# Blocks of the modulation are added up in one bank, with one copy and one turn per group of blocks

## The edit

Blocks are put into groups: layer 0's blocks 0 to 3, layer 0's blocks 4 to 11, and layer 1's blocks 0 to 11 (`MOD_GROUPS`). All blocks of a group are added up in one bank, each in rows of its own: `condT` now has 54 columns for each slice, of which only columns 22 and 23 are not zero, and the block in place p of its group uses the 32 columns from 22 - 2p on. So its two rows come out as rows 2p and 2p + 1 of each strip, and the other rows get zeros added. Only the group's first unit starts the sum, and only its last one ends it. ScalarE copies the bank once for a group, and there is one turn (four matmuls) for a group, whose moving operand has two columns for each block. TensorE's waits on `mod_row` stand only before the three turns. The turn of the first group comes after block 3; that of the second after the scores of heads 0 and 1, ahead of the values; that of the third after head 23, as the last turn before. `fold` is made on the chip from the identity (24 columns), and `beforeb` from two other constants, so the load of the constants has 128 columns less.

```diff
-CST_W = dict(ident=128, ones=128, tri=128, mask=7 * 128, before=128, lower=64, iota=T,
-             slot=1, eps=2, pick=31, l2=2, fold=2)
+CST_W = dict(ident=128, ones=128, tri=128, mask=7 * 128, lower=64, iota=T,
+             slot=1, eps=2, pick=31, l2=2, fold=2, before=128)
...
+CST_ON_CHIP = CST["before"][0]
...
+MOD_GROUPS = [(0, 0, MOD_FIRST), (0, MOD_FIRST, MOD_B - MOD_FIRST), (1, 0, MOD_B)]
+
+
+def group_of(l, b):
+    return 2 if l else int(b >= MOD_FIRST)
...
-    condT = sb("condT", [128, KC, 32])
+    condT = sb("condT", [128, KC, 54])
+    fold = sb("fold", [128, 24])
...
                 b, q = n // 2, n % 2
+                b0, nb = MOD_GROUPS[group_of(l, b)][1:3]
+                p = b - b0
                 wait_unit(pe, ("mod", l, n, 0))
                 for k in range(4):
-                    last = mm(ps[bank][32 * k:32 * k + 32, :], condT[:, 4 * q + k, :],
-                              unit(("mod", l, n, 0))[:, k * 512:(k + 1) * 512], start=(q == 0), stop=(q == 1),
-                              tile_position=(0, 32 * k))
+                    last = mm(ps[bank][32 * k:32 * k + 32, :], condT[:, 4 * q + k, 22 - 2 * p:54 - 2 * p],
+                              unit(("mod", l, n, 0))[:, k * 512:(k + 1) * 512], start=(p == 0 and q == 0),
+                              stop=(p == nb - 1 and q == 1), tile_position=(0, 32 * k))
                 last.then_inc(sem["w_used"], 1)
 
-            def mod_turn(l, b, bank):
-
-                pe.wait_ge(sem["mod_row"], MOD_B * l + b + 1)
+            def mod_turn(g, bank):
+
+                l, b0, nb = MOD_GROUPS[g]
+                if g == 0:
+                    pe.wait_ge(sem["fold"], 1)
+                pe.wait_ge(sem["mod_row"], g + 1)
+                out = ps[bank][:, 8 * b0:8 * (b0 + nb)].rearrange("p (b q g) -> p q b g", b=nb, q=4)
                 for q in range(4):
-                    last = mm(ps[bank][:, (4 * b + q) * 2:(4 * b + q) * 2 + 2], modrow[:, b % 2, q * 128:(q + 1) * 128],
-                              C("fold"), start=True, stop=True)
+                    last = mm(out[:, q, :, :], modrow[:, g % 2, q * 128:(q + 1) * 128], fold[:, 0:2 * nb],
+                              start=True, stop=True)
                 last.then_inc(sem["mod_t"], 1)
...
             for b in range(MOD_FIRST):
-                if b >= 2:
-                    pe.wait_ge(sem["mod_row"], b - 1)
-                mod_unit(0, 2 * b, b % 2)
-                mod_unit(0, 2 * b + 1, b % 2)
+                mod_unit(0, 2 * b, 0)
+                mod_unit(0, 2 * b + 1, 0)
                 if b == 1:
                     pe.wait_ge(sem["ld_rest"], 32)
                     sum_squares(0)
-                if b:
-                    mod_turn(0, b - 1, 2)
-            mod_turn(0, MOD_FIRST - 1, 2)
+            mod_turn(0, 2)
 
             def mod0(n):
 
                 b = MOD_FIRST + n
-                pe.wait_ge(sem["mod_row"], b - 1)
-                mod_unit(0, 2 * b, 4 + b % 2)
-                mod_unit(0, 2 * b + 1, 4 + b % 2)
-                if n:
-                    mod_turn(0, b - 1, 7)
+                mod_unit(0, 2 * b, 4)
+                mod_unit(0, 2 * b + 1, 4)
...
             project("in", 0, 16, 0, h, "proj_ev", 0, mod0, gate)
-            mod_turn(0, MOD_B - 1, 7)
...
             scores(0)
             scores(1)
+            mod_turn(1, 3)
...
             def mod1(u):
 
-                if u >= 2 and u % 2 == 0:
-                    pe.wait_ge(sem["mod_row"], MOD_B + u // 2)
-                mod_unit(1, u, 3 if u < MOD_AHEAD else 6)
-                if u >= 2 and u % 2 == 0:
-                    mod_turn(1, u // 2 - 1, 7)
+                mod_unit(1, u, 7)
...
-                if n == 1:
-                    pe.wait_ge(sem["mod_row"], MOD_B + 1)
...
-            mod_turn(1, MOD_B - 1, 7)
+            mod_turn(2, 7)
...
-            L(A(condT[:, :, 0:2], M("cond").rearrange("p (k g) -> p k g", g=2), ACT.Silu), "cond")
+            L(A(condT[:, :, 22:24], M("cond").rearrange("p (k g) -> p k g", g=2), ACT.Silu), "cond")
...
-            def mod_rows(l, b, bank):
-                act.wait_ge(sem["w_used"], MOD_U * l + 2 * (b + 1))
-                if b >= 2:
-                    act.wait_ge(sem["mod_t"], MOD_B * l + b - 1)
-                A(modrow[:, b % 2, :], ps[bank][:, :], ACT.Copy).then_inc(sem["mod_row"], 1)
-
-            for b in range(MOD_FIRST):
-                mod_rows(0, b, b % 2)
-                if b == 0:
-                    norm_root(0)
+            def mod_rows(g, bank):
+                l, b0, nb = MOD_GROUPS[g]
+                act.wait_ge(sem["w_used"], MOD_U * l + 2 * (b0 + nb))
+                if g >= 2:
+                    act.wait_ge(sem["mod_t"], g - 1)
+                A(modrow[:, g % 2, :], ps[bank][:, :], ACT.Copy).then_inc(sem["mod_row"], 1)
+
+            norm_root(0)
+            mod_rows(0, 0)
...
-                if i % 2:
-                    mod_rows(0, MOD_FIRST + i // 2, 4 + (MOD_FIRST + i // 2) % 2)
+            mod_rows(1, 4)
...
-            for b in range(MOD_AHEAD // 2):
-                mod_rows(1, b, 3)
...
-                if n % 2 and n + MOD_AHEAD < MOD_U:
-                    mod_rows(1, (n + MOD_AHEAD) // 2, 6)
+                if n + MOD_AHEAD == MOD_U:
+                    mod_rows(2, 7)
...
-            L(V.tensor_copy(beforeb[:, :], C("before")))
+            L(tt(beforeb[:, :], C("tri"), ident, ALU.subtract))
+            L(V.reduce_sum(fold[:, :], ident.rearrange("p (k j) -> p j k", k=4)[:, 0:24, :], AX.X), "fold")
```

More of the change, by code:

```diff
@@ L155 @@
 SLOT, NTH, BEFORE = slots_of(UNITS)
-SEMS = """ld_small ld_rest ld_att ld_state st_mix st_small st_out w_used mod_row mod_t cond lamn lame lam sq ss rms hs h
+SEMS = """ld_small ld_rest ld_att ld_state st_mix st_small st_out w_used mod_row mod_t fold cond lamn lame lam sq ss rms hs h
  proj_ps proj_ev v_ps v_ev v_ev0 pad conv hst gate_ps gate_e lru_a lru_w ya
@@ L168 @@
 OVF = """over_w over_pe over_act over_dve""".split()
-ARENA = 29400
+ARENA = 29336
 TAIL = ARENA - NT * UNIT
@@ L183, in build @@
     ring = sb("ring", [128, NU, UNIT])
-    cst = sb("cst", [128, CST_N])
+    cst = sb("cst", [128, CST_ON_CHIP])
     sml = sb("sml", [128, SML_N])
@@ L995, in _ @@
             act.dma_start(sml[:, :], t["small"]).then_inc(sem["ld_small"], 16)
-            for dst, src in ((cst[:, :], t["const"]), (x[:, :, :], t["x"])):
+            for dst, src in ((cst[:, :], t["const"][:, 0:CST_ON_CHIP]), (x[:, :, :], t["x"])):
                 act.dma_start(dst, src).then_inc(sem["ld_rest"], 16)
@@ L1315, in vectors @@
             def vectors(l, bank, turned, m0, m1, norms):
-                dve.wait_ge(sem["mod_t"], MOD_B * l + turned)
+                dve.wait_ge(sem["mod_t"], turned)
                 L(tt(mod[:, l, m0:m1, :], ps[bank][:, 2 * m0:2 * m1].rearrange("p (m g) -> p m g", g=2),
@@ L1327, in apply_norm @@
                 if k == 0:
-                    vectors(0, 2, MOD_FIRST, 0, 16, (0,))
+                    vectors(0, 2, 1, 0, 16, (0,))
                 for c in range(KC):
@@ L1354, in _ @@
             L(ts(hh[:, :, 0:T], hh[:, :, 0:T], 0.044715, 1.0, ALU.mult, ALU.add))
-            vectors(0, 7, MOD_B, 16, 48, (1,))
+            vectors(0, 3, 2, 16, 48, (1,))
             dve.wait_ge(sem["ld_att"], 16 * 9)
@@ L1418, in residual @@
                     square(i)
-            vectors(1, 7, MOD_B, 0, 48, (0, 1))
+            vectors(1, 7, 3, 0, 48, (0, 1))
             residual(0, 0)
```

## The program it belongs to

```python
cond = jax.nn.silu(c)                                  # c: one vector of 1024 for each of two groups
for l in range(2):
    mod = cond @ w_mod[l] + b_mod[l]                   # w_mod[l]: 1024 x 6144
    sh1, sc1, gt1, sh2, sc2, gt2 = jnp.split(mod[:, None, :], 6, axis=-1)
    h = rmsnorm(x, norm1_g[l]) * (1 + sc1) + sh1
    y = even_mixer(h) if l == 0 else odd_mixer(h)      # l = 0: h @ w_in0, RG-LRU and band attention, @ w_out0
    x = x + gt1 * y
    h = rmsnorm(x, norm2_g[l]) * (1 + sc2) + sh2
    x = x + gt2 * moe(h, ...)                          # 64 experts, 8 for each row, and a shared one
y = rmsnorm(x, final_g)
```

## Where the time went without the edit

| | us |
|---|---|
| median of three runs | 1816.75 |
| the three runs | 1816.57, 1816.75, 1817.38 |
| span of the profiled execution | 1813.6 |
| median of the runs less that span | 3.15 |
| TensorE busy (matmuls) | 1696.4 |
| VectorE busy | 861.0 |
| ScalarE busy | 280.8 |
| granted TensorE clock, mean over the span | 0.954 |

### Profiler output for the unedited kernel

How to read it: one execution, slowest core, us unless ns; L and a number is a source line. 1 busy time by engine, 2 the same in 40 slices (tenths; PEclk the granted TensorE clock), 3 DMA queues, 4 the chain that set the end, 5 groups by cost and what they waited for, 6 DMA issues and landing times.

```text
span 1813.6 us, 25634 instructions
## 1 busy us (share of the span) xinstructions
PE 1696.4 (94%) x9272; PEld 971.4 (54%) x9272; DVE 861.0 (47%) x2513; ACT 280.8 (15%) x645; POOL 112.4 (6%) x115
## 2 busy tenths in 40 slices
PE   5999998999999999988999888878999999999996
PEld 2664576544444444435776877756544444444443
DVE  3206425455545554435672664335445554555444
ACT  2134313100100010003112112102100010001001
POOL 0000001000000000000000322000100000000000
PEclk9999789999999999998999899779999999999998
DMA  9967853699999999994331000033889999999993
GB/s 390 335 257 298 319 209 134 228 421 419 420 419 417 409 419 420 419 406 168 124 132 70 1 1 1 3 150 121 307 338 419 419 420 411 407 419 419 420 420 135
DMA packets 81235, 528.08 MB, mean 291 GB/s; under 512 B 13104, under 2 KB 13632, under 8 KB 20400
## 3 DMA queue, kind: packets, MB, share of 16 engines
q1 hardware_dynamic: 68256, 496.14, 67.0%
q0 software_dynamic: 9024, 20.03, 3.0%
q10 hardware_dynamic: 3824, 10.20, 1.6%
HBM read 533.04 MB, written 5.86 MB: 297 GB/s over the span
## 4 chain that ended last, share of the span: by engine, by line
PE 84%; DMA 8%; DVE 4%; issue 2%; ACT 1%; POOL 0%; SPq 0%; ACTq 0%; DVEq 0%
PE ps L665 21%; PE ps L463 14%; PE ps L709 12%; PE ps L692 11%; DMA ring<-in_wexp 4%; DMA arena<-in_wexp 3%; PE ps L649 3%; PE ps L426 3%; PE ps L612 2%; DVE arena L1267 2%; PE ps L922 1%; PE ps L435 1%; PE ps L925 1%; PE ps L443 1%; PE ps L532 1%
## 5 line engine op out<-in xcount | busy, mean ns | idle before, releaser
L1273 DVE SCALAR_TENSOR_TENSOR x<-ps,mod,x 128x256 f32<-128x256 f32 (+1 forms) x1024 | 329.1, 363 | 189.3 <-PE ps L709 120.3
L665 PE MATMUL ps<-arena 128*32 128x512 f32 (+2 forms) x1456 | 309.1, 609 | 8.4 <-DMA arena<-in_wexp 8.3
L709 PE MATMUL ps<-arena 128*128 128x288 f32 x960 | 264.8, 417 | 6.4 <-DVE x L1273 4.2
L709 PEld LDWEIGHTS ps<-arena 128*128 128x128 f32 x960 | 172.0, 189 | 139.6 <-issue 94.2
L665 PE MATMUL ps<-ring,arena 128*64 128x512 f32 (+1 forms) x976 | 211.4, 597 | 2.1 <-DMA arena<-in_wexp 2.1
L463 PE MATMUL ps<-h,ring 128*128 128x288 f32 x768 | 196.5, 417 | 2.1 <-ACT h L1022 2.1
L463 PEld LDWEIGHTS ps<-h,ring 128*128 128x128 f32 x768 | 149.0, 195 | 45.5 <-issue 4.2
L665 PEld LDWEIGHTS ps<-arena 128*32 128x32 f32 (+2 forms) x1456 | 92.6, 128 | 150.7 <-issue 150.2
L1267 DVE TENSOR_TENSOR arena<-ps,arena 128x256 f32<-128x256 f32 (+6 forms) x153 | 56.1, 373 | 211.5 <-issue 171.6
L692 PE MATMUL ps<-ring,arena 128*64 128x512 f32 (+2 forms) x624 | 134.4, 620 | 11.2 <-DMA ring<-in_wexp 11.2
L1590 DVE COPY arena<-ps 128x512 f32<-128x512 f32 x60 | 41.5, 692 | 172.2 <-PE ps L692 167.0
(11 more groups left out here) (273 smaller groups left out, 1640.1 us busy)
## 6 DMA issues: line engine op xcount, KB each, us to landing
arena<-in_wexp SPq DMA_DIRECT2D x210, 1024.0 KB, 23.3
ring<-in_wexp SPq DMA_DIRECT2D x180, 1024.0 KB, 23.1
ring<-in_wmod SPq DMA_DIRECT2D x48, 1024.0 KB, 9.6
ring<-in_win SPq DMA_DIRECT2D x26, 1024.0 KB, 4.9
ring<-in_wout SPq DMA_DIRECT2D x8, 1024.0 KB, 4.8
h_rows<-arena ACTq DMA_DIRECT2D x4, 512.0 KB, 2.6
x<-in_x ACTq DMA_DIRECT2D x1, 1152.0 KB, 16.1
out_y<-h SPq DMA_DIRECT2D x2, 576.0 KB, 2.8
```

What stands on the lines that cost most here:

```text
L665: last = mm(ps[2][w, :], xgT[:, r % 2, 4 * q + k, w], unit(("gu", l, s0 + i, q))[:, k * 512:(k + 1) * 512], start=(q == 0 and k == 0), sto ...
L709: mm(ps[ADD_BANKS[c]][:, 0:T], yb[:, r % 2, c * 128:(c + 1) * 128], onehot[:, r % 2, :], start=True, stop=True).then_inc(sem["add_ps"], 1)
L1273: return V.scalar_tensor_tensor(out=o, in0=a, scalar=s, in1=b, op0=op0, op1=op1)
```

## A guess before measuring

TensorE, busy 94% of the span, was taken as the bound. Terms 1.5 + 0.9 + 6.8 + 0.4 + 6.9 + 16.5 = 33.0 us less gave a 1780.6 span and 1783.75 run time, so 1784, range 1779 to 1797.

## Measured

Faster: a run takes 1.7% less time than it did.

The changed kernel takes 1786.55 us (median of four executions, 1785.87 to 1787.56), against 1816.66 of the kernel before on the same chip: a ratio of 0.9832, 95% interval 0.982 to 0.9844, or 30.1 us less. The forecast was 1784 within 1779 to 1797, and of the rivals it is A, the one in which the clock holds through heads 16 to 21.

A forecast was written before the change was run, and what follows sets the result against it.

The forecast's parts named there:

- A: The forecast itself: clock holds through the units of heads 16 to 21; 1784 us, own range 1780 to 1788; chance 0.42.
- before the first projection: Two blocks, an open copy and one turn replace four turns and two blocks; net 1.5 us less.
- loop over in0, and before the values: Seven turns leave the loop, 6.8 us less; before the values two turns become one, 0.4 less.
- to the start of unit 18: Heads 0 to 15: eight turns go, 7.8 us, with some 0.7 of new waiting for loads; net 6.9 less.
- unit 18 to the projection with w_out0: Heads 16 to 23: three turns go and the clock holds to the last mod unit; 16.5 us less.
- the small risk named at the end: In the sum of squares: squares coming 0.3 us later could delay the clock's rise near 29.2 us, costing 1.5 us.
- The wider output of the turn: Turns write 8, 16 or 24 columns in spaced pairs; three cost 0 to 3.2 us more, taken as 0.
- C: Clock falls at the first of heads 16 to 21, as today; 21.1 us less in total, 1796; chance 0.12.
- B: Clock falls partway through heads 16 to 21, two or three from the last unit; 27.0 us less, 1790; chance 0.28.
- D: Loads take over as the limit in the heads, and waits weaken the clock; about 1788 to 1793; chance 0.12.
- E: Slower: waits for loads in the first heads make the clock fall there and stay low; up to 1827; chance 0.03.
- F: No effect, if turns weren't on the path; 1817 us; chance 0.01.

The follow-up runs named there:

- only_l0: Changed kernel's grouping kept for layer 0's blocks only, layer 1's copied and turned one by one as in the kernel before; 1808.28 us, against 1817.82 before.
- fill_narrow: Changed kernel plus four unused two-column matmuls of a turn's shape in every second head from 0 to 20, with no copy or wait; 1806.38 us.
- fill_wide: Changed kernel plus four unused 128-column matmuls in every second head from 0 to 20, with no copy or wait; 1800.09 us.
- before_wide: Kernel before, nothing removed, each of its 24 turns given a moving operand of 128 columns in place of two; 1799.12 us, against 1817.34 before.
- all_three: Changed kernel with VectorE's new instructions behind the squares, dense matmuls in TensorE's early and tail waits, and the last turn moved earlier; 1781.45 us, 1786.25 when repeated.

## Looking back

### Why the prediction was right, by its own steps

The forecast of 33.0 us was met with 30.1, and its main step held: the clock stays up through heads 16 to 21. Terms, from the two profiled executions:

| step | forecast | trace |
|---|---|---|
| before the first projection | 1.5 | 0.3 (0.4 to 1.6 in six other executions of the same code) |
| clock of the first projection | 0.9 | 0.2 (0.7 to 0.9 in the six) |
| loop over in0, and before the values | 6.8 + 0.4 | 5.9 |
| to the start of unit 18 | 6.9 | 6.8 |
| unit 18 to the projection with w_out0 | 16.5 | 15.9 |
| after that | 0 | -1.4 |

*Before the first projection.* The order and its pieces are right: two blocks 3.62, an open copy, a turn of 1.04. From the end of the sum of squares to the first projection it is 7.56 us in place of 9.44, 1.9 less where 1.8 was forecast. What took the gain is the small risk named at the end, the clock's late rise in the sum of squares; it was given as 1.5 us and cost 1.2 in the profiled execution. It isn't a loss of the change as such: of six other executions of the same code, five have a gain of 0.8 to 1.6 us and only_l0 one of 0.4. VectorE's two new instructions took 0.29 and 0.32 us, and the squares came 0.36 us later, as taken.

*The loop.* This step has an error of mine: the seventh turn was counted twice, once among the seven of the loop and once in the 1.88 us before the values. Rows 5 show six turns up to 131.4 us. With six the two terms would have been 5.9 + 0.4 = 6.3 rather than 7.2. The rest, 0.4 us, is the price of a turn: a round fell from 10.71 to 9.81 us, 0.90 a turn and not 0.98. The projection behind the mod units takes 7.96 us now and took 7.87 before, so 0.09 us of each turn had covered something else.

*Heads 0 to 15.* Right in sum, and for a mixed reason. Two of its steps don't follow from their own numbers: ready at 16.2 to 17.6 us and needed at 17.1, the ring gives a wait of 0 to 0.5 us and not 1.5, and 7.8 less 0.7 is 7.1, not 6.9. The wait for the load was some 0.1. A turn gave 0.90 us, as in the loop: a head with a turn went from 2.99 us to 2.09 where nothing waits (head 4, from 159.59 to 161.68 on the timeline), 7.2 for eight. TensorE waits once for VectorE, 0.2 us ahead of the transposition for head 3, so VectorE's chain, forecast to stay under TensorE's time narrowly, is just over it there. From unit 2 to unit 18 it is 6.5 us less, and the rest up to 6.8 is mostly the wait for ScalarE's copy before unit 2, which went and did not come back. The misses cancel.

*Heads 16 to 23.* The mechanism was right and is shown by the pair fill_narrow and fill_wide and by before_wide: turns of two columns fill TensorE's time but not its array, and it was their presence among the short matmuls of 32 rows that lost the clock. The size was 0.6 us off. A head at full clock takes 2.76 us and not the 2.67 taken from one head of before (0.45 for five). The tail took 6.5 us, with the last turn at half clock (1.77), where 6.4 had been allowed for it.

*The wider output of the turn.* 1.04 us with 8 columns and 1.06 with 16; with 24, at half clock, 1.77, against 1.80 before. The Trainium skill's "PSUM — Partial Sum Buffer", section "Specifications (TRN2)", would have it significantly slower, since its pattern isn't contiguous; for pairs of columns at this size the trace doesn't agree, to within 0.1 us.

*After that.* The projection with w_out0 lost 0.6 us more to half clock than before, and the later stages 0.8 together, within the 2 us given for shifted dips.

*The base of the sum.* I set the median 3.15 us above the profiled span. What lies outside the span is 1.8 us in the changed kernel's profiled execution (1787.56 against 1785.8); the rest is that the profiled execution before lay below its median. The forecast of the span, 1780.6 us, missed by 5.2; that of the run time, 1783.75, by 2.8. The 2.4 us between the two are luck: the profiled execution before lay below its median and the one after above it.

Of the rivals, C is what only_l0 and fill_narrow show to happen while turns are there: both lose the clock in head 17. B was seen in no run. D hardly began: the loads run at 420 GB/s through the heads up to 204 us, and TensorE waits for one of them, for 0.1 us. E and F didn't occur.

### What to carry to other kernels

An instruction with a full weight load and hardly any columns costs its time twice: once on TensorE, and once more if it thins out the array's work enough to halve the clock for what follows. So look at the granted clock beside the busy share, and where the clock falls with TensorE at 100%, widen or merge the thin matmuls, or use them as places for useful work. And before a term rests on one profiled execution's clock, see how far single executions of one kernel lie apart; here it decided 2 us of a 2.4 us term.

### What the runs showed of the hardware that was not expected

Making 24 turns 64 times as wide cost 0.11 us each and made the kernel 18 us faster. The seven executions of the same opening code began the first projection anywhere from 39.55 to 40.77 us, by the place at which the clock rose. The clock column reads 1.00 for the start of a profile even where the pace is the one of half clock: in the earlier trace rows seven instructions of 288 columns take 3.4 us under a clock of 1.00, 0.48 us each. That is the pace of the changed kernel's twelve in 5.80 us at 0.50; the mean on the page is 0.26 (196.5 us for 768). And one kernel, all_three, has two heaps of times, 1778.75 to 1781.45 and 1785.2 to 1786.94 us, with mean clocks of 0.964 to 0.967 and 0.960 to 0.964.
